# A hybrid decoder layer on 8 cores: the w_down loads moved from the serial output tiles into the first group's up projection

**Profile.** One profiled execution on the slowest core, in us unless ns is written; L12 is line 12 of the kernel. 1 busy time (PEld: TensorE's weight loads), 2 busy tenths in 40 slices (PEclk: granted clock), 3 DMA queues, 4 the chain that ended last, 5 costly groups with the idle time before them and its releaser, 6 DMA issues.

```text
span 1384.5 us, 22476 instructions; the slowest of 8 cores (1374.9 to 1384.5 us)
## 1 busy us (share of the span) xinstructions
PE 1104.4 (80%) x6998; PEld 567.1 (41%) x6998; DVE 556.0 (40%) x1405; ACT 360.7 (26%) x556; POOL 561.2 (41%) x688
## 2 busy tenths in 40 slices
PE   2677889999898716499753329999899989998995
PEld 1344444444444304266541114444444434443442
DVE  0222333544435404667773650057405730671022
ACT  1111112232332211078751212211232223212300
POOL 5466663634525110000263116613475347334732
PEclk9898999999999958656655769999999999999998
DMA  9888853343322184166777997812495249314601
GB/s 147 128 130 124 146 109 79 84 104 89 91 79 69 55 170 92 51 178 181 204 211 211 201 194 124 138 30 77 108 152 118 79 96 154 88 46 91 108 31 45
DMA packets 95513, 159.66 MB, mean 115 GB/s; under 512 B 10812, under 2 KB 53052, under 8 KB 94376
## 3 DMA queue, kind: packets, MB, share of 16 engines
q0 software_dynamic: 29648, 70.04, 31.8%
q1 hardware_dynamic: 63440, 79.79, 19.4%
q10 hardware_dynamic: 2312, 8.41, 1.5%
HBM read 188.35 MB, written 39.88 MB: 165 GB/s over the span
## 4 chain that ended last, share of the span: by engine, by line
PE 63%; DMA 14%; DVE 8%; POOL 5%; issue 5%; ACT 3%; SPq 1%; DVEq 0%; POOLq 0%; ACTq 0%
PE pp L1446 17%; PE pp L1473 16%; PE pp L530 13%; PE pp L518 6%; DMA arenaZ<-GS 4%; PE pp L1419 3%; DMA arenaX<-w_in 2%; DMA arenaY<-OB 2%; PE pp L1201 2%; ACT arenaY L1236 1%; DMA arenaY<-c_cs 1%; DMA FSC<-arenaX 1%; DMA arenaX<-FSC 1%; PE pp L1462 1%; DVE arenaY L1268 1%
## 5 line engine op out<-in xcount | busy, mean ns | idle before, releaser
L530 PE MATMUL pp<-arenaX,arenaY 128*128 128x512 bf16 (+2 forms) x1080 | 244.9, 380 | 10.6 <-DMA arenaX<-w_in 10.5
L1446 PE MATMUL pp<-arenaY 128*128 128x512 bf16 x1024 | 233.4, 387 | 13.1 <-ACT arenaY L1529 13.1
L1473 PE MATMUL pp<-arenaX,arenaY 128*128 128x512 bf16 x1024 | 223.1, 379 | 2.2 <-POOL arenaY L1697 2.2
L1697 POOL TENSOR_TENSOR arenaY<-arenaY 128x512 bf16<-128x512 f32 x128 | 132.4, 1035 | 99.3 <-ACT arenaY L1546 99.3
L530 PEld LDWEIGHTS pp<-arenaX,arenaY 128*128 128x128 bf16 x1080 | 105.0, 101 | 121.5 <-issue 26.7
L1446 PEld LDWEIGHTS pp<-arenaY 128*128 128x128 bf16 x1024 | 98.9, 99 | 131.4 <-issue 22.5
L1473 PEld LDWEIGHTS pp<-arenaX,arenaY 128*128 128x128 bf16 x1024 | 99.6, 98 | 121.1 <-issue 3.1
L831 POOL TENSOR_TENSOR arenaY<-arenaY 128x256 bf16<-128x256 f32 (+3 forms) x74 | 42.2, 570 | 207.8 <-DVE arenaY L716 207.6
L1546 ACT ACTIVATE arenaY<-pp 128x512 f32<-128x512 f32 x128 | 76.4, 597 | 162.7 <-PE pp L1446 129.3
L1236 ACT ACTIVATE arenaY<-pp,negm 128x1024 bf16<-128x1024 f32 x96 | 101.7, 1111 | 59.4 <-PE pp L1201 47.7
L518 PE MATMUL pp<-arenaY,arenaX 128*128 128x512 bf16 x384 | 86.5, 385 | 24.5 <-DMA arenaY<-xt 24.5
(11 more groups left out here) (194 smaller groups left out, 1501.3 us busy)
## 6 DMA issues: line engine op xcount, KB each, us to landing
arenaY<-w_up POOLq DMA_DIRECT2D x64, 512.0 KB, 6.1
arenaY<-VV SPq DMA_DIRECT2D x69, 130.0 KB, 3.0
arenaY<-xt POOLq DMA_DIRECT2D x33, 256.0 KB, 7.2
OB<-arenaY SPq DMA_DIRECT2D x32, 260.0 KB, 2.4
arenaY<-OB SPq DMA_DIRECT2D x32, 260.0 KB, 3.4
arenaX<-w_down POOLq DMA_DIRECT2D x8, 1024.0 KB, 13.4
arenaX<-w_in POOLq DMA_DIRECT2D x28, 256.0 KB, 13.5
arenaX<-xt POOLq DMA_DIRECT2D x26, 256.0 KB, 6.4
```

The costliest lines, as they stand in the source:

```text
L530: ins = e.matmul(ps[b][:, c0:512], lhsT=x_t[:, c, :], rhs=w_in_sb[:, c, j * 512 + c0:(j + 1) * 512], start=c == 0, stop=c == 7)
L1446: ins = e.matmul(ps[use % 4], lhsT=wup[rk % 4][:, k % 2, c, :], rhs=x1T[:, c, :], start=c == 0, stop=c == 7)
L1473: ins = e.matmul(ps[use % 4], lhsT=hT[:, c, t * 128:(t + 1) * 128], rhs=wdn[:, c, half * 512:(half + 1) * 512], start=c == 0, stop=c == 31)
L1697: e.tensor_tensor(out=hT[:, k, :], in0=relu_t[hk % 2], in1=relu_t[hk % 2], op=ALU.mult).then_inc(s_hT, 1)
```

**Old kernel.**

| what | us |
|---|---|
| time, median of 3 (lowest, highest) | 1391.86 (1386.22, 1399.55) |
| profiled execution, its own time | 1386.0 |
| its span on the slowest core (7) | 1384.5 |
| output stage: first load issued | 738.17 |
| first group's up projection begins | 831.90 |
| last of its products done | 896.14 |
| sample down projection begins | 901.46 |

**Reference program.**

```python
def layer_output(x, o_att, y_ret, w_out, ln1_g, ln1_b, w_up, w_down, ln2_g, ln2_b):
    B, T, _ = x.shape
    heads = jnp.concatenate([o_att.reshape(B, T, W_ATT), y_ret], axis=-1).astype(x.dtype)
    mix = jnp.einsum('bte,ed->btd', heads, w_out)
    x1 = layernorm(ALPHA * x + mix, ln1_g, ln1_b)
    h = jnp.square(jax.nn.relu(jnp.einsum('btd,df->btf', x1, w_up)))
    ffn = jnp.einsum('btf,fd->btd', h, w_down)
    return layernorm(ALPHA * x1 + ffn, ln2_g, ln2_b)
```

**Patch.** The eight loads of w_down leave the loop over the serial tiles. GpSimd issues them in the first group's up projection instead, one after the squares of products 3, 7, 11, ..., 31, each behind the w_up load of that product, in the same queue.

```diff
@@ pool_output: up(g)
                 e.tensor_tensor(out=hT[:, k, :], in0=relu_t[hk % 2], in1=relu_t[hk % 2], op=ALU.mult).then_inc(s_hT, 1)
                 if k % 2 and hk // 2 + 4 < 64:
                     ring(hk // 2 + 4)
+                if g == 0 and k % 4 == 3:
+                    b = k // 4
+                    e.dma_start(out=wdn[:, 4 * b:4 * b + 4, :].rearrange("p c n -> p (c n)"), in_=w_down[b]).then_inc(s_wd, 16)
@@ pool_output: serial tiles
         for q in range(5):
             gate(q + 2)
-            for b in ((0, 1), (2, 3), (4, 5), (6,), (7,))[q]:
-                e.dma_start(out=wdn[:, 4 * b:4 * b + 4, :].rearrange("p c n -> p (c n)"), in_=w_down[b]).then_inc(s_wd, 16)
         e.wait_ge(s_lnp, 64)
```

**Estimate beforehand.** The prediction took GS loads queued beside w_down to bound the serial tiles, and TensorE, with GpSimd's queue 82% busy, the up projection. It summed -13 + 36.5 + 3, about +26 us, from 1391.9 to about 1418; predicted 1417 us, range 1402 to 1430.

**Effect.** Change in run time: +2.7%.

The kernel with the change took 1429.16 us (median of 4 runs, 1419.86 to 1503.5), the kernel before 1389.39 us beside it (1386.22 to 1399.55). The ratio is 1.0271, 95% interval 1.0206 to 1.0336. That is slower by about 38 us (29 to 47).

A forecast was written before the change was run, and what follows sets the result against it.

The forecast's parts named there:

- The gain in the serial tiles: Between serial tiles: without w_down, two steps of 16.7 and 21.8 us fall to 12.7 us, giving 13 us.
- The full queue: First up projection: w_up and w_down overfill GpSimd's queue; last piece lands about 106 us in, costing 36.5 us.
- The start of the backlog: First up projection: GpSimd's queue falls behind from product 3, about 12 us in.
- the 92 us for 15 buffers and 8 pieces: GpSimd's queue from product 3: 46 us for 15 w_up buffers plus 46 us for 8 w_down pieces.
- The waits of the products: First up projection: products wait for w_up from about the twentieth, covered by the later wait for the last piece.
- The restart at the low clock: Sample down projection: TensorE, idle some 20 us, restarts at the low clock and loses 3 us.
- The way to the other side: Up projection: queue's busy share holds slack, both loads fit beneath products, 13 us kept, 1379 us; faster by over 1%: 0.04.

**Why the prediction was right, and which of its terms were off.**

The prediction had the kernel slower by 26 us, at 1417 us with a range of 1402 to 1430. It measured 1429.16 us, a ratio of 1.0271 (1.0206 to 1.0336), which is some 38 us; the stages account for 34 us of it by the medians of the cores. The direction and the mechanism were right. The size was too small: the result is 1 us from the end of the range, and 26 us lie under the interval of 29 to 47.

**The main cause.** The w_down loads went from a stretch where they delayed a few small loads into one where the same queue was already 82% busy with w_up. There the queue is then full for 100 us, 16.27 MB at 167 GB/s, and the sample down projection (that of the four sample rows, which needs all eight pieces) begins 113.0 us after the start of the up projection, not 69.3. With half of w_down's bytes in the same eight loads it began after 88.9 us. With no w_down there at all (loaded in the attention stage) it began after 69.0 us. That is the cost of 44 us, and it hangs on bytes. Against it stand 11 us gained in the serial tiles, for 34 us in all.

**The gain in the serial tiles: right.** The prediction took the two steps from tile to tile that waited for a load queued beside w_down, 16.7 and 21.8 us, down to the 12.7 us of a step that waits for no load, for 13 us. On core 7 the serial part fell from 93.7 to 78.4 us, and from 89.5 to 78.6 us by the median of the cores. The four other kernels without w_down there (half of each piece, bf16 pieces, pieces issued early, pieces loaded in the attention stage) have 78.7 to 79.4 us. The core that the prediction read was the one with the largest gain, so 11 us is the fairer figure.

**The full queue: right, and too small.** The step was that two w_up buffers and a piece, 12 us of transfer, are asked for every 7.7 us of products, so that the last piece lands 106 us in. It landed at 112 on core 7. The start of the backlog was right (12.1 us in). The mis-sized term is the 92 us for 15 buffers and 8 pieces, which were 97.6 us. (12 + 92 make 104; the prediction says 106 and doesn't say where 2 us come from. Measured, the queue was not busy for 2.1 us of the 99.7, so 12.1 + 97.6 + 2.1 = 111.8 us.) A piece was priced at 5.8 us from one that had GpSimd's queue to itself (1.05 MB, so 181 GB/s landed and 362 read). In the full queue the two kinds of load together run at 333 GB/s read, and a piece costs (97.6 - 15 x 3.1) / 8 = 6.4 us if a buffer still costs 3.1. The stage lost 44 us in place of 36.5. That is the difference of 7 us between the forecast of 26 us and the 34 us of the stages; the serial tiles gave 2 us less than forecast and the rest of the kernel lost 2 us less, which cancel.

**What the queue is short of: bytes read.** The weights are f32 in HBM and bf16 in SBUF, so 167 GB/s landed are 333 GB/s read. When the pieces were read as bf16, with the same bytes landed, the stage took 87.6 us, and the queue landed 222 GB/s but read 329. The half pieces, which read as much (24.2 MB), took 88.9 us. That a load which casts is slow for another reason than its double bytes is not excluded: every load here that reads f32 also casts. The 330 GB/s are of this stage: w_down in the attention stage, 8.20 MB landed in 0.798 x 59 us, was read at 348 GB/s.

The Trainium skill, in "HBM Reference", section "Specifications (TRN2)", gives about 358 GB/s for a core when both cores of a pair stream. The 328 to 338 GB/s measured in the up projection, with all eight cores at the same work, lie 6 to 8% under it. By that page the limit would be the memory and not the queue; no run here separates the two, since no core ran alone.

**The waits of the products: right in kind, early by three.** The prediction had the products wait for w_up from about the twentieth, hidden behind the wait for the last piece. They waited from the seventeenth, every fourth one, 16.2 us in all, and 21.3 us more came in front of the sample down projection. Together with slow restarts they are one loss and not two: when the pieces were issued early, behind products 1 to 15, the final wait went, the waits for w_up grew to 28.8 us, the products slowed behind the waits cost 10.6 us in place of 4.3, and the stage took 110.1 us in place of 113.0.

**The restart at the low clock: right, 2 us in place of 3.** From 905 to 925 us TensorE stood idle, and the granted clock was 0.53 of full speed, near the lower of its two levels. The 64 matmuls of the sample down projection then took 16.2 us in place of 14.0, with the clock at 0.84 from 925 to 941 us.

**The way to the other side did not occur.** It held that a busy share of 82% leaves room for both loads beneath the products. The share was a fair measure: the time from the start of the up projection to the sample down projection grew by 44 us. What was free, 18% of 65 us or some 12 us, is far from the 51 us that the eight pieces need.

**What stays open.** About 4 us between the stages' sum (34 us) and the measured ratio (38 us, 29 to 47) lie within the interval; the median of 1425.35 us lies 36 us above the kernel before. The profiled execution had two cores (4 and 5) that reached the output stage some 15 us late, in stages that the change doesn't touch, and no run looks into that. Whether the limit of 330 GB/s is the memory's, the DMA engines' or that of casting loads is open too.

**What to carry to other kernels.**

Before a load is moved under a stage that computes without a gap, count what the stage's own stream leaves: the busy share of the queue, times the stage, against the bytes to be added, and in bytes read when the load casts from a wider type. Here 51 us of transfer went into 12 us of room, and the order of issue could only choose where the wait shows. A stage whose engines look busy and whose DMA share is 0.62 is no free place either: look at how many small loads it waits for, since a backlog of large packets in another queue makes each of them late.

**What the runs showed that was not expected.**

The cost of w_down's loads in the attention stage. A DMA share of 0.62 over 600 to 640 us and an idle GpSimd queue looked like room for 8.4 MB, with 0 to 10 us to pay; it cost 44 us on core 7. Loads of 130 KB from SyncE's queue took 30.6 us to land in place of 2.9 while w_down was coming in, and TensorE worked 9.3 us of 40 in place of 39.5. Separate queues did not protect them, as they did not protect the GS loads between the serial tiles (26 and 31 us to landing in the chain of waits of the kernel before).

The Trainium skill, in "DMA: Bandwidth & Descriptors", section "SWDGE vs HWDGE vs iDMA", says that both kinds of queue feed the same engines and that an engine goes round between its queues. This case's trace agrees, and shows by what the turns go. From 590 to 630 us of the kernel with w_down in the attention stage, while both queues had work, GpSimd's queue moved 851 packets and SyncE's 857, one for one; from 595 to 625 us the two counts differed by three at most on each of the eight cores. The turns are equal in packets and not in bytes: 6.16 MB against 0.80, and 90.4% of the engines' time against 10.3%. At 857 packets of SyncE's queue in 40 us on 16 engines a packet gets its turn every 0.75 us. A piece of w_down is 144 packets, 9 for each engine; if a load of VV, also one for 128 partitions, is as many, it takes about 6.7 us by itself, and one with four others ahead of it in its queue about 34 us. That is an estimate from these numbers; the attention stage issued ten loads in a row, and the measured median was 30.6 us.
